# First mixer: projections for the second mixer's memory and the output gates change places in TensorE's order

### What does this kernel compute?

```python
def mem_attention(q, mem_n, w_mem_kv):
    k, v = split_cols(mem_n @ w_mem_kv, (MEM_WIDTH, MEM_WIDTH))
    ...
    s = jnp.einsum('bshd,bmhd->bhsm', qh, k).astype(jnp.float32) * (MEM_HEAD_DIM ** -0.5)
    p = jax.nn.softmax(s, axis=-1).astype(v.dtype)
    return jnp.einsum('bhsm,bmhd->bshd', p, v).reshape(bsz, seq, MEM_WIDTH)

# layer 0
q, k, v, r, glr, mq = split_cols(
    hn @ w_in_a[i],
    (GLA_KEY_WIDTH, GLA_KEY_WIDTH, MAIN_WIDTH, MAIN_WIDTH, GLA_GATE_RANK, MEM_WIDTH))
log_a = jax.nn.log_sigmoid(
    (glr @ w_gla_gate2[i] + b_gla_gate2[i]).astype(jnp.float32)) / GLA_GATE_TAU
o = gla_scan(q * (GLA_DK ** -0.5), k, v, log_a)      # (heads split off)
o = rmsnorm(o, gla_onorm[i]) * jax.nn.silu(r.reshape(bsz, seq, GLA_HEADS, GLA_DV))
mixed = jnp.concatenate([o.reshape(bsz, seq, MAIN_WIDTH), mem_attention(mq, mem_n, w_mem_kv[layer])], axis=-1)
x = x + mixed @ w_out[layer]
```

### What does the change do?

KM1 and VM1 leave their places behind decay levels 1 and 2; KM1 goes behind the memory outputs MV and ahead of O, VM1 behind O and ahead of TO. The four output-gate projections each move up: R00 behind level 1, R10 behind level 2, R01 behind the first two memory scores, R11 behind the last two, so that nothing lies between level 5, level 6 and KH. PM moves from behind O to behind KH, and MV to behind the states U. ACT and DVE read the results in the new order. The second mixer's normed memory (`mT1`) gets memory of its own, for it must last longer; the turned probabilities keep the old place. Weight units r0 and mem1 swap slots and order.

```diff
--- before.py
+++ after.py
@@ -88,15 +88,15 @@
 def early_jobs():
     names = [f"TX{i}" for i in range(4)] + ["GLR", "Z0", "Z1", "Q0", "Q1", "K0", "K1"]
     names += [f"TM{i}" for i in range(4)] + ["MQ", "B0", "B1", "KM0", "VM0"]
-    names += ["V00", "V10", "L0_0", "L0_1", "V01", "V11", "L1_0", "L1_1", "KM1", "L2_0", "L2_1", "VM1", "L3_0", "L3_1"]
-    names += ["SM0", "SM1", "R00", "L4_0", "L4_1", "R10", "SM2", "SM3", "L5_0", "L5_1", "R01", "R11", "L6_0", "L6_1"]
-    names += ["KH0", "KH1"]
+    names += ["V00", "V10", "L0_0", "L0_1", "V01", "V11", "L1_0", "L1_1", "R00", "L2_0", "L2_1", "R10", "L3_0", "L3_1"]
+    names += ["SM0", "SM1", "R01", "L4_0", "L4_1", "SM2", "SM3", "R11", "L5_0", "L5_1", "L6_0", "L6_1"]
+    names += ["KH0", "KH1"] + [f"PM{i}" for i in range(4)]
     names += [f"U{c}_{hp}" for c in range(3) for hp in range(2)]
-    names += ["O00", "O01", "O10", "O11"] + [f"PM{i}" for i in range(4)] + ["MV"]
+    names += ["MV", "KM1", "O00", "O01", "O10", "O11", "VM1"]
     names += [f"TO{i}" for i in range(4)] + ["WA0", "WB0", "WA1", "WB1"]
     names += [f"TF{i}" for i in range(4)]
 
-    jobs = [(n, names.index("PM0") % 8 if n == "MV" else i % 8) for i, n in enumerate(names)]
+    jobs = [(n, i % 8) for i, n in enumerate(names)]
 
     jobs += [(f"Y{i}", i) for i in range(4)]
     for f in range(NF):
@@ -196,7 +196,8 @@
         ident = const("ident")
         g = Carve(arena)
         mT0 = g(2048).rearrange("p (c s) -> p c s", c=KC)
-        mT1 = g(2048).rearrange("p (c s) -> p c s", c=KC)
+        mT1 = place("mem_turned1", XS, KC * S).rearrange("p (c s) -> p c s", c=KC)
+        probs_turned = g(2048)
         zbuf = g(2304)
         qT, kT, bT = (g(1024) for _ in range(3))
         decay = g(1024)
@@ -211,7 +212,7 @@
         la_v = la.rearrange("p (b n) -> p b n", b=TB)
         state = zbuf.rearrange("p (c h v) -> p c h v", c=3, h=GH)
         pm0 = mT0.rearrange("p c s -> p (c s)").rearrange("p (b h m) -> p b h m", b=TB, h=MH)
-        pmT0 = mT1.rearrange("p c s -> p (c s)").rearrange("p (m b h t) -> p m b h t", m=2, b=TB, h=MH)
+        pmT0 = probs_turned.rearrange("p (m b h t) -> p m b h t", m=2, b=TB, h=MH)
 
         f = Carve(arena)
         fqT = f(FH * S).rearrange("p (h s) -> p h s", h=FH)
@@ -354,8 +355,8 @@
             ("mem0", 3, cols(a["w_mem_kv"][0], 0, 512), "VM0"),
             ("v0", 1, cols(w_in_a, 768, 1152), "V10"),
             ("v1", 2, cols(w_in_a, 1152, 1536), "V11"),
-            ("mem1", 0, cols(a["w_mem_kv"][1], 0, 512), "VM1"),
-            ("r0", 3, cols(w_in_a, 1536, 1920), "R10"),
+            ("r0", 0, cols(w_in_a, 1536, 1920), "R10"),
+            ("mem1", 3, cols(a["w_mem_kv"][1], 0, 512), "VM1"),
             ("r1", 1, cols(w_in_a, 1920, 2304), "R11"),
             ("out0a", 2, cols(a["w_out"][0], 0, 512), "WA1"),
             ("out0b", 0, cols(a["w_out"][0], 512, 1024), "WB1"),
@@ -622,14 +623,14 @@
             level_exp(1)
             level_exp(2)
             level_exp(3)
-            evacuate("VM1", [(vm1[:, :, :].rearrange("p b n -> p (b n)"), bank("VM1")[:, :], 1.0)])
+            output_gate(0, 0)
             level_exp(4)
+            output_gate(1, 0)
             level_exp(5)
 
             softmax_mem(0, "SM0", 0, 0)
             softmax_mem(0, "SM1", 1, 0)
-            output_gate(0, 0)
-            output_gate(1, 0)
+            output_gate(0, 1)
             softmax_mem(0, "SM2", 2, 0)
             softmax_mem(0, "SM3", 3, 0)
 
@@ -637,10 +638,11 @@
             nc.scalar.activation(decay[0:DK, :], bT[0:DK, :], ACT.Exp).then_inc(sem("decay_exp"), 1)
             act.wait_ge(sem("key_diff"), 1)
             nc.scalar.activation(bT[0:DK, :], bT[0:DK, :], ACT.Exp).then_inc(sem("key_exp"), 1)
-            output_gate(0, 1)
             output_gate(1, 1)
             evacuate("KH0", [(khat[:, 0, :, :].rearrange("p h k -> p (h k)"), bank("KH0")[:, 0:384], 1.0)])
             evacuate("KH1", [(khat[:, 1, :, :].rearrange("p h k -> p (h k)"), bank("KH1")[:, 0:384], 1.0)])
+            for i in (0, 2):
+                evacuate(f"PM{i}", [(pmT0[:, i % 2, i // 2, :, :].rearrange("p h t -> p (h t)"), bank(f"PM{i}")[:, :], 1.0)])
             read(act, "R11")
             for b in range(TB):
                 nc.scalar.activation(mixed[:, b, 0:MAIN], mixed[:, b, 0:MAIN], ACT.Silu).then_inc(sem("output_gates"), 1)
@@ -655,9 +657,7 @@
                                              ACT.Square, accum_out=o_sq[:, n:n + 1]).then_inc(sem("o_squares"), 1)
                     if b == 0 and i == 1:
                         act.wait_ge(sem("o_squares"), 4)
-                if b == 0:
-                    for i in (0, 2):
-                        evacuate(f"PM{i}", [(pmT0[:, i % 2, i // 2, :, :].rearrange("p h t -> p (h t)"), bank(f"PM{i}")[:, :], 1.0)])
+            evacuate("VM1", [(vm1[:, :, :].rearrange("p b n -> p (b n)"), bank("VM1")[:, :], 1.0)])
             for i in (0, 2):
                 evacuate(f"TO{i}", two_chunks(f"TO{i}", hT, "onorm", i))
 
@@ -1018,7 +1018,6 @@
             level_mask(1)
             level_prod(2)
             level_diff(3)
-            evacuate("KM1", two_heads("KM1", kmT1))
             level_mask(2)
             level_prod(3)
             level_diff(4)
@@ -1046,6 +1045,8 @@
             nc.vector.tensor_tensor(prod[1][0:DK, :], bT[0:DK, :], kT[0:DK, :], ALU.mult).then_inc(sem("key_prod"), 1)
             level_mask(6)
 
+            for i in (1, 3):
+                evacuate(f"PM{i}", [(pmT0[:, i % 2, i // 2, :, :].rearrange("p h t -> p (h t)"), bank(f"PM{i}")[:, :], None)])
             for c in range(3):
                 for i in range(2):
                     name = f"U{c}_{i}"
@@ -1077,9 +1078,8 @@
                         inv[:, b, :].unsqueeze(2).to_broadcast([P, MH, MD]), ALU.mult)
                 last.then_inc(read_sem(name), 1)
 
-            for i in (1, 3):
-                evacuate(f"PM{i}", [(pmT0[:, i % 2, i // 2, :, :].rearrange("p h t -> p (h t)"), bank(f"PM{i}")[:, :], None)])
-
+            memory_values(0, "MV", "SM3")
+            evacuate("KM1", two_heads("KM1", kmT1))
             dve.wait_ge(sem("o_squares"), 8)
             nc.vector.tensor_scalar(o_mean, o_sq, 1.0 / DV, EPS, ALU.mult, ALU.add).then_inc(sem("mean_gla"), 1)
             dve.wait_ge(sem("rstd_gla"), 1)
@@ -1091,7 +1091,6 @@
                         last = nc.vector.scalar_tensor_tensor(part, bank(f"O{b}{i}")[:, DV * (h % 2):DV * (h % 2) + DV],
                                                               o_rstd[:, 4 * b + h:4 * b + h + 1], part, ALU.mult, ALU.mult)
                     last.then_inc(read_sem(f"O{b}{i}"), 1)
-            memory_values(0, "MV", "SM3")
             for i in (1, 3):
                 evacuate(f"TO{i}", two_chunks(f"TO{i}", hT, "onorm", i))
 
@@ -1503,22 +1502,19 @@
             level(0)
             main_values(1)
             level(1)
-            wkv1 = weights(pe, "mem1")
-            columns_by("KM1", mT1, wkv1, [0, P], P)
+            output_gates(0, 0)
             level(2)
-            memory_values_of("VM1", mT1, wkv1)
+            output_gates(1, 0)
             level(3)
             read(pe, "MQ"), read(pe, "KM0")
             memory_scores("SM0", 0, mqT0, kmT0)
             memory_scores("SM1", 1, mqT0, kmT0)
-            output_gates(0, 0)
+            output_gates(0, 1)
             level(4)
-            output_gates(1, 0)
             memory_scores("SM2", 2, mqT0, kmT0)
             memory_scores("SM3", 3, mqT0, kmT0)
+            output_gates(1, 1)
             level(5)
-            output_gates(0, 1)
-            output_gates(1, 1)
             level(6)
             pe.wait_ge(sem("key_prod"), 1)
             for b in range(TB):
@@ -1527,6 +1523,30 @@
                     last = nc.tensor.transpose(bank(f"KH{b}")[:, DK * h:DK * h + DK], prod[1][0:DK, S * h + P * b:S * h + P * b + P],
                                                ident[0:DK, 0:DK])
                 last.then_inc(full_sem(f"KH{b}"), 1)
+
+            def memory_transposes(prefix, probs):
+                for i in range(4):
+                    b, mc = divmod(i, 2)
+                    name = f"{prefix}{i}"
+                    free(pe, name)
+                    for h in range(MH):
+                        last = nc.tensor.transpose(bank(name)[:, P * h:P * h + P], probs[:, b, h, P * mc:P * mc + P], ident)
+                    last.then_inc(full_sem(name), 1)
+
+            def memory_outputs(name, prefix, probsT, vm):
+                for i in range(4):
+                    read(pe, f"{prefix}{i}")
+                free(pe, name)
+                for b in range(TB):
+                    for h in range(MH):
+                        for mc in range(2):
+                            last = mm(bank(name)[:, 256 * b + MD * h:256 * b + MD * h + MD], probsT[:, mc, b, h, :],
+                                      vm[:, mc, MD * h:MD * h + MD], start=(mc == 0), stop=(mc == 1))
+                last.then_inc(full_sem(name), 1)
+
```

(53 more changed lines are left out.)

### Where does the old version spend its time?

One profiled execution on the slowest core, in us unless ns is written; L12 is line 12 of the kernel. 1 busy time (PEld: TensorE's weight loads), 2 busy tenths in 40 slices (PEclk: granted clock), 3 DMA queues, 4 the chain that ended last, 5 costly groups with the idle time before them and its releaser, 6 DMA issues.

```text
span 1350.3 us, 24643 instructions
## 1 busy us (share of the span) xinstructions
PE 1278.4 (95%) x11376; PEld 721.7 (53%) x11376; DVE 268.6 (20%) x523; ACT 235.6 (17%) x490; POOL 38.9 (3%) x45
## 2 busy tenths in 40 slices
PE   5999898999988999799999999999999999999992
PEld 3877647888876876534444444444444344344340
DVE  2225434444423232310000000000000000000002
ACT  3111323444413241010010000100000100000001
POOL 1000000000002000000000000000000000000000
PEclk9999998999998999799999999999999999999996
DMA  8433226556241428739999999999999999999942
GB/s 300 146 104 124 94 62 220 186 187 218 72 152 42 151 84 335 271 130 337 345 394 380 369 393 359 387 387 361 394 383 362 393 378 374 393 374 369 393 157 104
DMA packets 170911, 360.06 MB, mean 267 GB/s; under 512 B 4062, under 2 KB 57486, under 8 KB 169136
## 3 DMA queue, kind: packets, MB, share of 16 engines
q1 hardware_dynamic: 168032, 349.91, 71.0%
q0 software_dynamic: 2016, 5.41, 1.2%
q10 hardware_dynamic: 752, 3.08, 0.6%
HBM read 354.16 MB, written 5.24 MB: 266 GB/s over the span
## 4 chain that ended last, share of the span: by engine, by line
PE 93%; DVE 3%; DMA 1%; issue 1%; POOL 1%; ACT 0%; SPq 0%; POOLq 0%; DVEq 0%; ACTq 0%
PE bank L1781 23%; PE bank L1426 17%; PE bank L1791 13%; PE bank L1817 11%; PE bank L1820 6%; PE bank L1594 5%; PE bank L1596 5%; PE bank L1595 5%; PE bank L1801 1%; PE bank L1410 1%; PE bank L1482 1%; DMA x<-in_x 1%; PE bank L1844 1%; PE bank L1835 1%; PE bank L1489 1%
## 5 line engine op out<-in xcount | busy, mean ns | idle before, releaser
L1781 PE MATMUL bank<-gate_up,expert_tokens 128*32 128x512 f32 (+1 forms) x3072 | 317.1, 561 | 0.7 <-DVE expert_tokens L1312 0.7
L1781 PEld LDWEIGHTS bank<-gate_up,expert_tokens 128*32 128x32 f32 x3072 | 100.8, 110 | 183.5 <-issue 167.9
L1817 PE MATMUL bank<-down,expert_out 128*32 128x512 f32 x1408 | 192.5, 592 | 0.4 <-ACT expert_out L823 0.4
L1791 PE MATMUL bank<-gate_up,expert_tokens 128*32 128x256 f32 x2816 | 175.6, 380 | 0.0
L1319 DVE TENSOR_TENSOR expert_hidden<-expert_hidden,bank 128x256 f32<-128x256 f32 (+1 forms) x96 | 32.8, 342 | 619.5 <-ACT expert_hidden L798 543.9
L798 ACT ACTIVATE expert_hidden<-bank 128x256 f32<-128x256 f32 (+1 forms) x96 | 30.8, 321 | 661.6 <-PE bank L1781 507.7
L1791 PEld LDWEIGHTS bank<-gate_up,expert_tokens 128*32 128x32 f32 x2816 | 93.3, 110 | 67.1 <-issue 7.3
L1820 PE MATMUL bank<-down,expert_out 128*32 128x256 f32 x1408 | 120.4, 379 | 0.0
L1426 PE MATMUL bank<-raw,hT 128*128 128x384 f32 (+1 forms) x320 | 119.7, 532 | 0.1
L1820 PEld LDWEIGHTS bank<-down,expert_out 128*32 128x32 f32 x1408 | 49.8, 110 | 103.9 <-issue 103.9
L1426 PEld LDWEIGHTS bank<-raw,hT 128*128 128x128 f32 x320 | 60.5, 191 | 54.4 <-issue 30.8
(11 more groups left out here) (221 smaller groups left out, 972.0 us busy)
## 6 DMA issues: line engine op xcount, KB each, us to landing
gate_up<-in_w_moe_gate SPq DMA_DIRECT2D x40, 2048.0 KB, 16.1
gate_up<-in_w_moe_up SPq DMA_DIRECT2D x40, 2048.0 KB, 21.5
down<-in_w_moe_down SPq DMA_DIRECT2D x40, 2048.0 KB, 14.2
raw<-in_w_ff_gate SPq DMA_DIRECT2D x11, 1024.0 KB, 5.8
raw<-in_w_ff_up SPq DMA_DIRECT2D x11, 1024.0 KB, 8.2
raw<-in_w_ff_down SPq DMA_DIRECT2D x11, 1024.0 KB, 9.8
raw<-in_w_in_a SPq DMA_DIRECT2D x6, 1536.0 KB, 7.1
raw<-in_w_out SPq DMA_DIRECT2D x4, 2048.0 KB, 8.9
```

The lines of the kernel that those rows point to most:

```text
L1781: last = mm(own(dst, q), e_xT[:, c, TILE * t:TILE * t + TILE], wt[:, :, c, half * hh:half * hh + half], start=(c == 0), stop=(c == KC - 1))
L1791: last = mm(own(dst, q), e_xT[:, c, 2 * TILE:CAP], wt[:, :, c, P * q:P * q + P], start=(c == 0), stop=(c == KC - 1))
L1817: mm(own(psum[Y_BANK], q), e_hT[:, lo:lo + TILE], wt[:, m_, 512 * half:512 * half + 512], **ends)
```

### How long did it take before?

| | |
|---|---|
| median of 3 runs | 1353.3 us (1352.61 to 1353.83) |
| the profiled execution's own time | 1352.14 us |
| its span in the profile | 1350.3 us |
| busy in the span: PE (TensorE), DVE, ACT, POOL | 1278.4, 268.6, 235.6, 38.9 us |
| share of the chain that ended last on PE | 93% |
| mean granted TensorE clock over the span | 0.972 |

### What was expected?

TensorE was taken to set the pace where the change acts: -6.2 us of old waits, +3.1 us for a new wait and -0.9 us for the clock gave -4.0 us, so 1349.3 us, range 1347.6 to 1351.7.

### What happened to the run time?

The changed kernel took 1345.51 us (median of 4, 1344.71 to 1346.11) where the kernel before took 1352.95 us (median of 4, 1352.53 to 1353.83).

What follows compares the result with a forecast made beforehand.

Steps and rivals of the forecast that it cites:

- all four of its waits: TensorE from 77 to 171 us, ahead of turned mixed rows, O, MV and U: all should go, -6.2 us.
- the new wait ahead of the turned keys: Behind levels 5 and 6, TensorE waits for DVE's last key product: about +3.1 us.
- the clock's term: Output projection should start at full clock, old loss 1.7 us; half counted for a possible new dip: -0.9 us.
- a dip behind the new wait: Low clock that the 3.1 us wait ahead of the turned keys may bring; allowed for by counting half, -0.9 us.
- Everything later inherits: Work behind the reordered part was to take over the sum of -4.0 us.
- The case named for the other side: Wait ahead of turned keys 2 us longer, dip as costly as old, VM1 not quite covering gating: gain near zero, 1353.5 us.

### Why was the prediction right about the waits and wrong about the size?

The change took 7.4 us off the kernel (1352.95 to 1345.51 us, ratio interval 0.9927 to 0.9961) where 4.0 us was forecast. The main cause is twofold. Some 3.2 us are TensorE's idle time: waits of 6.2 us went and waits of 3.0 us came. The larger part, the 4.2 us that are left, is in the main TensorE's granted clock: less time at half clock in the whole program. That filling waits wins clock, and that the clock wins time, was shown alone: with the order left as before and only the two longest waits filled with transposes that nobody reads, the kernel took 1349.1 us beside 1353.1 us, 4.0 us less, with no idle time won. That the same 4.0 us stand in the changed kernel is an estimate, for it has a wait and at times a low stretch of its own.

The traces say where its gain lies. Of the 6.0 us between the first pair of traces (1350.3 and 1344.3 us) 3.0 us lie in the reordered part, where the low stretch that went and the one that came cancel, 1.5 us behind it and 1.5 us ahead of it. Of the 7.7 us to a second trace of the changed kernel (1342.6 us) 4.6, 2.2 and 0.9 us lie there. That the 1.5 and 0.9 us ahead of the reordered part are the change's work is not shown: a trace of the changed kernel with only the second mixer's memory values moved ahead of the linear attention's outputs does not have them.

- The prediction said that TensorE sets the pace in the first mixer and that all four of its waits (2.4, 2.1, 1.0 and 0.7 us) would be covered by the moved work. Right: none of them is left. With the second mixer's memory values put ahead of the outputs of the linear attention again, the gating of these outputs lay bare as a wait of 5.5 us and the kernel took 1355.3 us.
- It said that DVE's last key product would then be exposed and put the new wait ahead of the turned keys at 3.1 us. Right in kind, 0.4 us too much: 2.7 us. It left out a wait of 0.3 us ahead of the output projection, for the copies of the turned rows, which the low clock had covered before. Net idle time won: 3.1 us forecast, and 6.2 - 2.7 - 0.3 = 3.2 us in the trace.
- The step that failed is the clock's term, put at -0.9 us. It counted one low stretch of 3.4 us, behind the old waits, at 0.43 x 4 = 1.7 us, and half of that back for a dip behind the new wait. In its place the stretch at 171 us was worth 1.1 us (124.1 to 123.0 us for the reordered part with the waits filled), and the dip behind the new wait came in one trace of the changed kernel (0.50 for 3.4 us from 137.7 us, 1.6 us more for the reordered part) and not in another. What it missed is larger: it took the clock as a matter of the stage in which the waits are, and it is one of the whole program. Behind the output projection, in work that the change does not touch, the clock was at half for 47.8 us in the trace before, and for 37.5 and 34.1 us in the two traces of the changed kernel, and that work took 1149.1, 1147.6 and 1146.9 us. The term that was put at 0.9 us came to 4.2 us as what is left of the medians (7.4 less 3.2), and to 5.3 us in a second comparison (8.5 less 3.2; 1344.75 beside 1353.28 us).
- "Everything later inherits" the gain, it said; later work did more than inherit. The kernel before with its waits filled shows the same: low clock of 34.1 us behind the output projection, and 1147.4 us there.
- The case named for the other side, a new wait 2 us longer than read with a dip as costly as the old one, did not come: such a dip came once, but the wait was shorter than read.
- The two placements (memory of its own for the normed memory, two weight units swapped) were taken as free, and are: with them alone the kernel took 1353.3 us beside 1352.6 us.

How a wait of the first mixer comes to decide the clock 30 to 400 us later is shown in part. The low clock behind the output projection goes with where the first low stretch falls in the work there: it begins 4.0 to 4.2 us behind the end of the projection in the four traces with 47.8 us of low clock, and 8.3 and 8.4 us behind it in the two with 34.1 us. A low stretch in the first mixer, or idle time, moves the later work in time, and so changes that place. The nearest pair is the kernel before and the same kernel with its waits filled. Both have a low stretch near 24 us (24.3 and 24.1 us) and differ up to the end of the projection in the one at 171 us, which puts that end at 201.2 and 200.1 us; the next low stretch then begins at 205.2 and at 208.4 us. That this shift is what decides is argued from such pairs and not shown by a run that shifts the work and does nothing else. It is no simple rule "none early, few later": the changed kernel with the last output gate between levels 5 and 6 had no low clock from 76 to 192 us, and yet 47.8 us of it later, with the next stretch 4.1 us behind the projection. Its reordered part was 5.0 us shorter than that of the changed kernel, its time only 3.4 us (1342.1 us). How often each place comes over many runs is not known beyond the mean clocks: 0.977 to 0.979 in 9 runs of the changed kernel, 0.969 to 0.977 in 43 runs of the kernel before.

The Trainium skill, "TensorE: Matmul & The Clock Gate", in "What's actually happening", says that the chip's watch on TensorE's activity runs free, does not start anew with the kernel, and that the same kernel can so meet low clock for different numbers of matmuls. The traces agree: the changed kernel had the low stretch behind its wait of 2.7 us once and not the other time, with 3.23 and 1.91 us for the same 16 transposes behind it.

### What carries over to other kernels?

Where TensorE bounds the kernel, price a wait as its length plus the low clock behind it, and look for that low clock in the whole program and not only in the stage: here a net 3.2 us of waits went and the time fell by 7.4 us. Low clock has no fixed price: 3.4 us of it cost 1.1 and 1.6 us in the first mixer, and 13.7 us of it only 2.3 us behind the output projection. Before work is reordered, fill the waits with matmuls that write to a free bank; it is a change of a few lines that shows what the clock alone is worth (here 4.0 us). And leave the range wider on both sides for the clock, since a gain of 1 to 5 us in one part was partly given back in another (the last gate between levels 5 and 6 won 5.0 us in place and 3.4 us in the time; covering the wait at the start won 1.4 us in place, and the median rose by 2.0 us).

### What did the runs show of the hardware that was not expected?

- The granted clock was either 1.00 or 0.50 (2.4 or 1.2 GHz) in every stretch of the eight traces; the 0.57 read over 171 to 175 us was 3.4 us at 0.50 with an edge of full clock.
- A wait of 0.8 to 0.9 us near 22 us, among narrow matmuls with 16 output rows, was followed by 3.4 us at 0.50 from about 24 us on in four traces; with 0.6 us for the same wait, in three traces, the clock stayed at full. The length of the wait need not be the cause: the 16 matmuls ahead of it took 3.61 to 3.63 us in the four traces and 3.80, 3.93 and 4.61 us in the three, so TensorE came to the wait later there and waited less.
- The same kernel can spread by 6 us with its mean clock: the kernel before took 1355.9 us at 0.969 and 1349.8 us at 0.976 on one chip, while the changed kernel stayed within 1344.4 to 1345.9 us at 0.978 to 0.979 there.
